# A hybrid decoder step on eight cores: the matrix-memory read-out with tokens on partitions, and a transpose back

## The chip, the cores and the metric

The kernel runs on the 8 cores of one Trainium2 chip. Each core has TensorE (PE) for matrix products, VectorE (DVE), ScalarE (ACT) and GpSimd (POOL) for element work, and SyncE (SP), which issues transfers. The time of an execution is that of its slowest core, in microseconds (us); the times of several executions are given by their median.

## What is computed

One inference step of a one-layer decoder trunk with width 1024: a prompt of 2048 tokens and 8 samples of 8 tokens. One projection of the normalised input feeds three groups: an mLSTM matrix memory (4 heads of 256), a gated short convolution and a cross-attention into 256 memory tokens. Their outputs go through one output projection, a residual and a final norm. The part that the change touches is the mLSTM read-out of a head, for the token t:

```python
num = w_inter[..., None] * einsum('bthd,bhde->bhte', qb, C) + einsum('bhts,bshe->bhte', S, vb)
den = w_inter * einsum('bthd,bhd->bht', qb, n) + sum(S, axis=-1)
h = num / maximum(abs(den), exp(-m_t))[..., None]
C_new = w_C * C + einsum('bhs,bshd,bshe->bhde', w_s, kb, vb)
h = rms_norm(sigmoid(o_pre) * h, g_head) * silu(z_ml)
```

`S` are the decayed causal scores of q and k; `C` and `n` are the state that enters, which is kept as one matrix of 258 columns (`HE`): 256 of C, n, and a zero.

## The kernel before

**Tiling.** Each core owns 256 consecutive prompt tokens and one sample's 8 tokens, 264 columns (`N`) in all, with the features on partitions. The state that enters its tokens is rebuilt from the up to 14 tiles of 128 tokens ahead of them ("pre", `PT` = 14, lines 698 to 729): for each head and tile it projects k and v and adds the outer product to the state in `bank[2]` and `bank[3]` ("state_update", L639). Then come the own tokens' projections ("ft"), the heads' read-outs, the memory attention ("xa_...") and the output projection ("out", 16 half units).

**Number format.** To keep float32 accuracy at a higher rate, a large operand is split into a high part in the fp32r format and a low part, the rest. A product is then three fp32r matmuls, high x high, high x low, low x high (`split_product`, L628 to L632). Small products, those of the sample's 8 tokens above all, are plain float32 matmuls; the trace shows each as two instructions. In its rows the operands are moving, then stationary: `bank<-kvh,xth` moves kvh over the weights xth.

**Order.** A planner (`plan`, L63 to L189) writes one list of jobs, and each engine walks it in the same order and does its own share, kept apart by semaphores. Where a tile's preparation stands in that list follows from `prep`: a transfer by SP, then the high part on ACT (L945 for weights, L964 for x), then the low part on DVE (L1197, L1215) or POOL (L585, `POOL_UNITS`). Results of a job go to a ring of four PSUM banks (`RING`, `ring`, L404): group g uses bank 4 + g % 4, and `begin` (L613) waits until the group four before it has been taken out. Jobs of a head's read-out are laid between the pre tiles of the next head (`steps`, L94); those of head 3, which has no next head, stand in a list written by hand (L112 to L119), between the memory's norm and products ("mem_...", "mk", "mv"), the query units ("qx") and the first output units.

**A head's read-out before.** "turn" (L770) transposes k and v to tokens on partitions; its two 8-row results are copied by DVE (L1451, L1452). "scores" (L789) makes the decayed scores, keys on partitions, for two blocks of keys: 256 and 128 queries. "inter" (L801) multiplies the state with the queries: twice 128 features of C, then n spread over 128 columns (`nbh`, `nbl`, made by ACT at L1042; `nbs` by POOL at L609), so that the denominator stands on every partition; the sample's columns are six float32 products (L815). DVE multiplies each by `w_inter`, spread over partitions (`bcs`, L1472). "intra" (L817) does the same with v and the scores, the row sum by a product with ones (L828, L829), three float32 products for the sample (L831); DVE adds (L1479). "den" (L1484 to L1486) makes the reciprocal, 128x264; "gated" (L1487) applies the output gate and the reciprocal. "square", "norm", "root" and "rows" are the head norm and the gate path. "update" (L837) adds the own tokens' outer product to the state; for the sample two float32 products of 8 rows (L845).

**Norms.** In head 0, the squares of a tile's tokens are summed over tokens' features by DVE and then over partitions by float32 products with ones, one for each tile, two after every second tile ("sum_norms", L621). The own tokens' squares go through eight float32 products (L656 to L662).

## Time and profile before

| | |
|---|---|
| time, median of 3 runs (range) | 719.84 us (717.73 to 720.12) |
| the profiled execution's own time | 719.96 us |
| its span, core 4, the slowest | 718.4 us |
| spans of the cores | 713.7 to 718.4 us |
| PE busy | 704.6 us (98%), 4745 matmuls |
| DVE, ACT, POOL busy | 387.6, 311.8, 178.6 us |
| moved between HBM and the core | 82.75 MB read, 4.26 MB written |

The profile is of one execution, on its slowest core. A matmul's recorded time runs to its modelled end and overlaps the next one's, so the sum over matmuls says less than the distance from one start to the next. An idle stretch of an engine that isn't late for anybody costs nothing. The granted clock is a share of TensorE's full clock.

### The profile page before, as it was taken

How to read it: one execution, taken by the hardware profiler on the slowest of the kernel's cores; microseconds unless marked ns; L12 is line 12 of the kernel's file. 1: busy time of each engine (PE TensorE's matmuls, PEld its weight loads, DVE VectorE, ACT ScalarE, POOL GpSimd, SP SyncE). 2: the span in 40 equal slices, each digit the busy share in tenths (PEclk: the TensorE clock that was granted, in tenths of full speed). 3: DMA queues.
4: the chain of work that ended last, by engine and by line, in shares of the span. 5: the costliest groups of instructions: out<-in, count | busy, mean ns of one | idle time of the engine just before them, and what ended most of it. 6: DMA issues, size and time to landing. Idle time of an engine off the chain costs nothing.

```text
span 718.4 us, 13208 instructions; the slowest of 8 cores (713.7 to 718.4 us)
## 1 busy us (share of the span) xinstructions
PE 704.6 (98%) x4745; PEld 649.4 (90%) x4745; DVE 387.6 (54%) x691; ACT 311.8 (43%) x595; POOL 178.6 (25%) x105
## 2 busy tenths in 40 slices
PE   8999999999999999999999999999999999999994
PEld 7999999999988888898888889889888889988994
DVE  4784646677655353636437263554464438756323
ACT  4745524566443234334413433533234146375451
POOL 3232311100123212015221211532221025332350
PEclk9999999999999999999999999999999999999898
DMA  8433404366823224263321335623222244545551
GB/s 236 157 93 137 147 31 130 91 197 199 191 70 119 59 89 95 52 195 137 138 69 39 115 62 177 227 98 116 89 88 53 88 105 147 151 148 170 155 173 61
DMA packets 27521, 87.87 MB, mean 122 GB/s; under 512 B 3380, under 2 KB 5952, under 8 KB 27328
## 3 DMA queue, kind: packets, MB, share of 16 engines
q1 hardware_dynamic: 27008, 86.98, 40.3%
q8 instruction: 39, 0.64, 0.4%
q14 instruction: 26, 0.21, 0.1%
q10 hardware_dynamic: 448, 0.04, 0.0%
HBM read 82.75 MB, written 4.26 MB: 121 GB/s over the span
## 4 chain that ended last, share of the span: by engine, by line
PE 94%; DMA 2%; DVE 1%; ACT 1%; issue 1%; SPq 0%; DVEq 0%; ACTq 0%
PE bank L630 30%; PE bank L631 29%; PE bank L632 29%; DMA raw_late<-w_all 2%; PE bank L845 1%; PE bank L815 1%; PE bank L831 1%; PE bank L685 1%; PE bank L661 1%; PE bank L625 0%; PE bank L864 0%; PE bank L836 0%; DVE rs L1576 0%; ACT memq L1103 0%; SPq L479 0%
## 5 line engine op out<-in xcount | busy, mean ns | idle before, releaser
L630 PE MATMUL bank<-kvh,xth 128*128 128x512 f32 (+2 forms) x560 | 196.4, 351 | 0.4 <-DVE kvl L1204 0.4
L632 PE MATMUL bank<-kvh,xtl 128*128 128x512 f32 (+2 forms) x560 | 194.3, 347 | 0.0
L631 PE MATMUL bank<-kvl,xth 128*128 128x512 f32 (+2 forms) x560 | 194.3, 347 | 0.0
L568 POOL TENSOR_TENSOR xraw<-xraw,cols 128x1024 f32<-128x1024 f32 x54 | 112.4, 2084 | 283.4 <-DMA xraw<-x_pre 219.3
L632 PEld LDWEIGHTS bank<-kvh,xtl 128*128 128x128 f32 x560 | 105.2, 188 | 13.7
L630 PEld LDWEIGHTS bank<-kvh,xth 128*128 128x128 f32 x560 | 105.4, 188 | 13.4 <-issue 1.2
L631 PEld LDWEIGHTS bank<-kvl,xth 128*128 128x128 f32 x560 | 105.3, 188 | 12.0
L630 PE MATMUL bank<-xnh,sth 128*128 128x264 f32 (+1 forms) x384 | 110.7, 288 | 0.0
L632 PE MATMUL bank<-xnh,stl 128*128 128x264 f32 (+1 forms) x384 | 109.3, 285 | 0.0
L631 PE MATMUL bank<-xnl,sth 128*128 128x264 f32 (+1 forms) x384 | 109.3, 285 | 0.0
L971 ACT ACTIVATE kh<-bank,wcol 128x256 fp32r<-128x256 f32 x42 | 19.9, 475 | 166.7 <-PE bank L632 166.7
L1215 DVE TENSOR_TENSOR xtl<-xraw,xth 128x1024 fp32r<-128x1024 f32 x54 | 68.6, 1271 | 36.7 <-ACT xth L964 34.9
L1197 DVE TENSOR_TENSOR stl<-raw,sth 128x1024 fp32r<-128x1024 f32 x55 | 72.3, 1314 | 28.3 <-ACT sth L945 26.9
L945 ACT ACTIVATE sth<-raw 128x1024 fp32r<-128x1024 f32 x72 | 75.8, 1053 | 14.0 <-PE bank L632 10.5
L1238 DVE SCALAR_TENSOR_TENSOR kl<-bank,wcol,kh 128x256 fp32r<-128x256 f32 x42 | 20.3, 483 | 112.9 <-ACT vh L976 112.9
L630 PEld LDWEIGHTS bank<-xnh,sth 128*128 128x128 f32 x384 | 72.3, 188 | 0.9 <-issue 0.8
L631 PEld LDWEIGHTS bank<-xnl,sth 128*128 128x128 f32 x384 | 72.2, 188 | 0.1
L632 PEld LDWEIGHTS bank<-xnh,stl 128*128 128x128 f32 x384 | 72.1, 188 | 0.0
L964 ACT ACTIVATE xth<-xraw 128x1024 fp32r<-128x1024 f32 x54 | 57.0, 1055 | 10.5 <-POOL xraw L568 10.4
L585 POOL TENSOR_TENSOR stl<-raw,sth 128x1024 fp32r<-128x1024 f32 x17 | 43.2, 2540 | 65.5 <-ACT sth L945 65.5
L630 PE MATMUL bank<-yh,sth 128*128 128x264 f32 x128 | 37.6, 294 | 0.0
L632 PE MATMUL bank<-yh,stl 128*128 128x264 f32 x128 | 37.4, 292 | 0.0
(360 smaller groups left out, 1262.8 us busy)
## 6 DMA issues: line engine op xcount, KB each, us to landing
raw<-w_all SPq DMA_DIRECT2D x87, 512.0 KB, 4.9
xraw<-x_pre SPq DMA_DIRECT2D x56, 512.0 KB, 4.5
bcs<-row_home SPq DMA_DIRECT2D x4, 396.0 KB, 8.1
xo<-x_own SPq DMA_DIRECT2D x2, 532.0 KB, 9.5
xres<-x_own SPq DMA_DIRECT2D x1, 1056.0 KB, 8.8
y_out<-rs SPq DMA_DIRECT2D x4, 264.0 KB, 2.4
c<-C_start SPq DMA_DIRECT2D x4, 258.0 KB, 6.2
C_own_out<-Cf SPq DMA_DIRECT2D x4, 258.0 KB, 4.6
```

The lines of the kernel that those rows point to most:

```text
L568: pool.tensor_tensor(r, r, gmain.unsqueeze(2).broadcast_to([P, KD, P]), ALU.mult).then_inc(S["x_scaled"], 1)
L585: pool.tensor_tensor(lo, raw_of(n), hi.bitcast(F32), ALU.subtract).then_inc(low_done(n)[0], 1)
L630: pe.matmul(out, lhs[0], rhs[0], start=first, stop=False, skip_group_check=True)
L631: pe.matmul(out, lhs[0], rhs[1], start=False, stop=False, skip_group_check=True)
L632: return pe.matmul(out, lhs[1], rhs[0], start=False, stop=last, skip_group_check=True)
L661: m = pe.matmul(out[:, 0:NX], ones[:, :], sqx[:, k, :], start=k == 0, stop=k == KD - 1)
L945: act.activation(halves(n)[0], raw_of(n), ACT.Copy).then_inc(S["w_high"], 1)
L964: act.activation(xth[:, p % 2], xraw[:, p % XRAW], ACT.Copy).then_inc(S["x_high"], 1)
L971: act.activation(kh[:, s, :], of[:, 0:HD], ACT.Identity, scale=wcol[:, i, h:h + 1]).then_inc(S["kv_high"], 1)
L1197: dve.tensor_tensor(lo, raw_of(n), hi.bitcast(F32), ALU.subtract).then_inc(low_done(n)[0], 1)
L1215: dve.tensor_tensor(xtl[:, p % 2], xraw[:, p % XRAW], xth[:, p % 2].bitcast(F32), ALU.subtract).then_inc(S["x_low"], 1)
L1238: dve.scalar_tensor_tensor(kl[:, s, :], of[:, 0:HD], wcol[:, i, h:h + 1], kh[:, s, :].bitcast(F32), ALU.mult, ALU.subtract).then_inc(S["kv ...
```

## The change

The read-out of a head turns round: tokens stand on partitions, features in columns.

- "inter": the queries (128 tokens at a time) are the stationary operand, the state with its 258 columns moves, so the denominator is column 256 and needs no product of its own. The sample: two float32 products with 8 stationary and 258 moving columns. ACT takes the results out with `w_inter` as a scale per partition. `nbh`, `nbl` and `nbs` go.
- "intra": the scores are stationary, v with its ones column moves; token block 0 has one key block, block 1 two. The sample is one fp32r product in which high and low parts are stacked in the rows: 8 rows at each of 0, 32 and 64 (`kws`, `vts`, `wts` with `LAST` = 72 rows, zero between), so that one pass adds up the three partial products. "update" uses the same stacks. ACT and DVE fill them in "turn" and "scores".
- "den" works on 128x3 and divides each token's row on DVE and ACT; the new job "back" transposes the head's result to features on partitions (six transposes), and "gated" reads them out of the bank.
- `w_inter` and the floor `exp(-m)` come as columns by six more small transposes in "own_columns"; `bcs` and `row_home` keep one of three rows, and SP two fewer stores and waits.
- Tile sums: a transpose of the partial sums and a reduction on DVE ("take_norms") take the place of the product with ones. The own squares are first added in pairs by DVE, and four products stay.
- The rows of head 0's weights grow from 520 to 528 columns (`KV_ROW`).
- Head 3's list has a new order, and other weight units have their low parts made on POOL.

```diff
+KV_ROW = 528
...
-POOL_UNITS = {("mk", 0), ("mk", 1), ("mk", 3), ("mv", 1), ("mv", 2), ("qx", 0), ("qx", 2), ("qx", 3), ("w_out", 0, 0), ("w_out", 0, 1),
-              ("w_out", 2, 1), ("w_out", 3, 1), ("w_out", 4, 0), ("w_out", 4, 1), ("w_out", 5, 1), ("w_out", 7, 0)}
+POOL_UNITS = {("mk", 0), ("mk", 1), ("mk", 3), ("mv", 1), ("mv", 2), ("qx", 0), ("qx", 2), ("w_out", 0, 0), ("w_out", 0, 1), ("w_out", 1,
+              1), ("w_out", 2, 1), ("w_out", 3, 0), ("w_out", 3, 1), ("w_out", 4, 0), ("w_out", 4, 1), ("w_out", 6, 0), ("w_out", 6, 1),
+              ("w_out", 7, 0), ("w_out", 7, 1)}
...
-    steps = {1: ["turn"], 2: ["scores"], 4: ["inter"], 5: ["intra"], 6: ["den"], 7: ["gated"], 8: ["square"], 9: ["norm"], 10: ["root"],
+    steps = {1: ["turn"], 2: ["scores"], 4: ["inter"], 5: ["intra"], 6: ["den"], 7: ["back", "gated"], 8: ["square"], 9: ["norm"], 10: ["root"],
              11: ["rows"], 12: ["update"]}
...
-    jobs += [ft("k", h, 0), ("mem_square",), ("last_update", h), ("mem_add",), ("state", h), ft("k", h, 1), ("mem_sum",),
-             ("mem_root",), ft("v", h, 0), ft("v", h, 1), ("y_split", 0), ft("qx", 0), ("turn", h), ("scores", h), ("y_split", 1),
-             ("mem_scale",), ("inter", h), ft("qx", 1), ("out", 0, 0), ("intra", h), ("mem_split",), ft("qx", 2), ("update", h),
-             ("den", h), ("gated", h), ("out", 1, 0), ft("mk", 0), ("square", h), ft("mk", 1), ("xa_scores", 0), ft("mk", 2),
-             ("xa_probs", 0), ("xa_scores", 1), ft("qx", 3), ft("mk", 3), ("xa_turn", 0), ("norm", h), ("xa_probs", 1),
-             ("xa_scores", 2), ("root", h), ft("mv", 0), ("xa_turn", 1), ("out", 2, 0), ("xa_probs", 2), ("xa_scores", 3),
-             ("xa_out", 0), ("rows", h), ("xa_probs", 3), ft("mv", 1), ("xa_out", 1), ("xa_turn", 2), ("xa_turn", 3), ("y_split",
-             2), ("xa_out", 2), ("xa_out", 3), ("y_split", 3), ("y_split", 4), ("out", 3, 0)]
+    jobs += [ft("k", h, 0), ("mem_square",), ("last_update", h), ("mem_add",), ft("k", h, 1), ("state", h), ("mem_sum",), ft("v",
+             h, 0), ft("v", h, 1), ("mem_root",), ("y_split", 0), ft("qx", 0), ("turn", h), ("scores", h), ("mem_scale",),
+             ("y_split", 1), ft("qx", 1), ("inter", h), ("mem_split",), ("out", 0, 0), ("intra", h), ("update", h), ("out", 1, 0),
+             ("den", h), ft("qx", 2), ("back", h), ("gated", h), ft("mk", 0), ("square", h), ft("mk", 1), ("xa_scores", 0),
+             ft("mk", 2), ("xa_probs", 0), ("xa_scores", 1), ft("qx", 3), ft("mk", 3), ("xa_turn", 0), ("xa_probs", 1),
+             ("xa_scores", 2), ("norm", h), ft("mv", 0), ("xa_turn", 1), ("out", 2, 0), ("xa_probs", 2), ("xa_scores", 3),
+             ("xa_out", 0), ("root", h), ("xa_probs", 3), ("rows", h), ft("mv", 1), ("xa_out", 1), ("xa_turn", 2), ("xa_turn", 3),
+             ("y_split", 2), ("xa_out", 2), ("xa_out", 3), ("y_split", 3), ("out", 3, 0), ("y_split", 4)]
...
+    kws, vts = place("kws", [LAST, HD], F32R), place("vts", [LAST, HE], F32R)
...
+    Wt, wts = place("Wt", [P, 3 * P + TS]), place("wts", [LAST, TS], F32R)
...
-                sp.dma_start(row_home[0], negM[:, :]).then_inc(S["rows_kept"], 16)
-                sp.wait_ge(S["own_rows_ready"], 4)
-                sp.dma_start(row_home[1], wi[:, :]).then_inc(S["rows_kept"], 16)
-                sp.wait_ge(S["em_ready"], 1)
-                sp.dma_start(row_home[2], em[:, :]).then_inc(S["rows_kept"], 16)
+                sp.dma_start(row_home, negM[:, :]).then_inc(S["rows_kept"], 16)
...
+            wait(pe, S["norms_taken"], 2 * q)
             for i in (2 * q, 2 * q + 1):
                 pe.wait_ge(S["x_summed"], i + 1)
-                pe.matmul(bank[2][:, 2 * i:2 * i + 2], ssq[:, i % 4, :], ones[:, 0:2], start=True, stop=True,
-                          skip_group_check=True).then_inc(S["x_normed"], 1)
+                pe.transpose(bank[2][:, P * (i % 4):P * (i % 4 + 1)], ssq[:, i % 4, :], ident[:, :]).then_inc(S["x_normed"], 1)
...
-                for i in range(2):
-                    pe.wait_ge(S["own_squared"], i + 1)
-                    for k in range(4 * i, 4 * i + 4):
-                        m = pe.matmul(out[:, 0:NX], ones[:, :], sqx[:, k, :], start=k == 0, stop=k == KD - 1)
+                pe.wait_ge(S["own_added"], 1)
+                for k in range(4):
+                    m = pe.matmul(out[:, 0:NX], ones[:, :], sqx[:, k, :], start=k == 0, stop=k == 3)
...
-                pe.wait_ge(S["nb_ready"], 4 * (h + 1))
-                pe.wait_ge(S["nbs_ready"], h + 1)
                 pe.wait_ge(S["c0_loaded"], 16 * (h + 1))
-                for n in range(3):
-                    out = begin(gs[n])
+                for n in range(2):
+                    out, t = begin(gs[n]), slice(P * n, P * (n + 1))
                     for d in range(2):
-                        c = slice(P * n, P * (n + 1))
-                        lhs = (Ch[:, d, c], Cl[:, d, c]) if n < 2 else (nbh[:, d, :], nbl[:, d, :])
-                        split_product(out[:, 0:OWN], lhs, (qh[:, d, 0:OWN], ql[:, d, 0:OWN]), d == 0, d == 1)
-                    for d in range(2):
-                        lhs = c0[:, d, P * n:P * (n + 1)] if n < 2 else nbs[:, d, :]
-                        m = pe.matmul(out[:, OWN:N], lhs, qs[:, d, :], start=d == 0, stop=d == 1, skip_group_check=True)
+                        m = split_product(out[:, 0:HE], (qh[:, d, t], ql[:, d, t]), (Ch[:, d, :], Cl[:, d, :]), d == 0, d == 1)
                     m.then_inc(filled(gs[n])[0], 1)
+                out = begin(gs[2])
+                for d in range(2):
+                    m = pe.matmul(out[0:TS, 0:HE], qs[:, d, :], c0[:, d, :], start=d == 0, stop=d == 1)
+                m.then_inc(filled(gs[2])[0], 1)
...
-                for n in range(3):
-                    out, c = begin(gs[n]), slice(P * n, P * (n + 1))
-                    for tt, (t, s) in enumerate(((slice(0, OWN), slice(0, OWN)), (slice(P, OWN), slice(OWN, 3 * P)))):
-                        if n < 2:
-                            split_product(out[:, t], (vth[:, tt, c], vtl[:, tt, c]), (swh[:, s], swl[:, s]), tt == 0, tt == 1)
-                        else:
-                            pe.matmul(out[:, t], ones_r[:, :], swh[:, s], start=tt == 0, stop=False, skip_group_check=True)
-                            pe.matmul(out[:, t], ones_r[:, :], swl[:, s], start=False, stop=tt == 1, skip_group_check=True)
-                    lhs = vts[:, c] if n < 2 else ones[0:TS, :]
-                    pe.matmul(out[:, OWN:N], lhs, Wt[0:TS, 3 * P:3 * P + TS], start=True, stop=True,
-                              skip_group_check=True).then_inc(filled(gs[n])[0], 1)
+                for n in range(2):
+                    out = begin(gs[n])
+                    for tt in range(n + 1):
+                        s = slice(P * (n + tt), P * (n + tt + 1))
+                        m = split_product(out[:, 0:HE], (swh[:, s], swl[:, s]), (vth[:, tt, :], vtl[:, tt, :]), tt == 0, tt == n)
+                    m.then_inc(filled(gs[n])[0], 1)
+                out = begin(gs[2])
+                pe.wait_ge(S["sample_low"], 3 * h + 3)
+                pe.matmul(out[0:TS, 0:HE], wts[:, :], vts[:, :], start=True, stop=True).then_inc(filled(gs[2])[0], 1)
+            elif kind == "back":
+
+                h = job[1]
+                for e in range(2):
+                    out, c = begin(gs[e]), slice(P * e, P * (e + 1))
+                    if e == 0:
+                        pe.wait_ge(S["own_divided"], h + 1)
+                        pe.wait_ge(S["num_divided"], 2 * (h + 1))
+                    for n in range(2):
+                        pe.transpose(out[:, P * n:P * (n + 1)], num[:, n, c], ident[:, :])
+                    pe.transpose(out[:, OWN:N], num[0:TS, 2, c], ident[0:TS, 0:TS]).then_inc(filled(gs[e])[0], 1)
...
+                out = ring(gs[2])
+                act.wait_ge(*filled(gs[2]))
+                act.wait_ge(S["stacks_set"], 1)
+                for first in (0, 32):
+                    act.activation(kws[first:first + TS, :], out[0:TS, 0:HD], ACT.Identity, scale=scol[:, H + h:H + h + 1]).then_inc(S["sample_high"], 1)
+                for first in (0, 64):
+                    act.activation(vts[first:first + TS, 0:HD], out[0:TS, HD:2 * HD], ACT.Copy).then_inc(S["sample_high"], 1)
...
+                for first in (0, 32):
+                    act.activation(wts[first:first + TS, :], Wt[0:TS, 3 * P:3 * P + TS], ACT.Copy).then_inc(S["wts_high"], 1)
+            elif kind == "inter":
+                h = job[1]
+                if h:
+                    act.wait_ge(*filled(GROUPS[JOBS.index(("back", h - 1))][1]))
+                for n, rows in enumerate((P, P, TS)):
+                    act.wait_ge(*filled(gs[n]))
+                    act.activation(num[0:rows, n, 0:HE], ring(gs[n])[0:rows, 0:HE], ACT.Identity,
+                                   scale=tcol[0:rows, 0, n, h:h + 1]).then_inc(freed(gs[n]), 1)
+            elif kind == "den":
+                act.wait_ge(S["den_ready"], job[1] + 1)
+                for n, rows in ((0, P), (2, TS)):
+                    act.activation(num[0:rows, n, 0:HD], num[0:rows, n, 0:HD], ACT.Identity, scale=rden[0:rows, n:n + 1]).then_inc(S["num_divided"], 1)
...
+        def take_norms(q):
+
+            dve.wait_ge(S["x_normed"], 2 * q + 2)
+            parts = bank[2][:, :].rearrange("p (i n) -> p i n", i=4)[:, 2 * (q % 2):2 * (q % 2) + 2, :]
+            dve.tensor_reduce(msc[:, 2 * q:2 * q + 2], parts, axis=AX.X, op=ALU.add).then_inc(S["norms_taken"], 2)
...
+            if kind == "own_square":
+                dve.wait_ge(S["own_squared"], 2)
+                dve.tensor_tensor(sqx[:, 0:4, :], sqx[:, 0:4, :], sqx[:, 4:8, :], ALU.add).then_inc(S["own_added"], 1)
...
+            elif kind == "pre" and job[1] == 0 and job[2] % 2 == 0 and job[2]:
+                take_norms(job[2] // 2 - 1)
...
+                dve.wait_ge(S["sample_high"], 4 * (h + 1))
+                dve.scalar_tensor_tensor(kws[64:64 + TS, :], out[0:TS, 0:HD], scol[:, H + h:H + h + 1], kws[0:TS, :].bitcast(F32), ALU.mult,
+                                         ALU.subtract).then_inc(S["sample_low"], 1)
+                dve.tensor_tensor(vts[32:32 + TS, 0:HD], out[0:TS, HD:2 * HD], vts[0:TS, 0:HD].bitcast(F32), ALU.subtract).then_inc(S["sample_low"], 1)
...
+                dve.tensor_tensor(wts[64:64 + TS, :], Wt[0:TS, 3 * P:3 * P + TS], wts[0:TS, :].bitcast(F32), ALU.subtract).then_inc(S["sample_low"], 1)
...
+                    dve.tensor_tensor(num[0:rows, n, 0:HE], ring(gs[n])[0:rows, 0:HE], num[0:rows, n, 0:HE], ALU.add).then_inc(freed(gs[n]), 1)
...
-                then(dve.scalar_tensor_tensor(rd[:, :], num[:, 2, :], -1.0, num[:, 2, :], ALU.mult, ALU.max))
-                then(dve.tensor_tensor(rd[:, :], rd[:, :], bcs[:, 2, :], ALU.max))
-                then(dve.reciprocal(num[:, 2, :], rd[:, :]))
+                wait(dve, S["num_divided"], 2 * h)
+                then(dve.scalar_tensor_tensor(rden[:, :], num[:, :, HD], -1.0, num[:, :, HD], ALU.mult, ALU.max))
+                then(dve.tensor_tensor(rden[:, :], rden[:, :], tcol[:, 1, :, h], ALU.max))
+                dve.reciprocal(rden[:, :], rden[:, :]).then_inc(S["den_ready"], 1)
+                dve.wait_ge(S["den_ready"], h + 1)
+                dve.tensor_scalar(num[:, 1, 0:HD], num[:, 1, 0:HD], rden[:, 1:2], None, ALU.mult).then_inc(S["own_divided"], 1)
             elif kind == "gated":
-                then(dve.scalar_tensor_tensor(hb[:, :, :], tho[:, :, :], 1.0, num[:, 0:2, :], ALU.add, ALU.mult))
-                dve.tensor_tensor(hb[:, :, :], hb[:, :, :], num[:, 2, :].unsqueeze(1).broadcast_to([P, 2, N]), ALU.mult).then_inc(stepped("gated", 0)[0], 1)
+                for e, g in enumerate(GROUPS[JOBS.index(("back", job[1]))]):
+                    dve.wait_ge(*filled(g))
+                    m = dve.scalar_tensor_tensor(hb[:, e, :], tho[:, e, :], 1.0, ring(g)[:, 0:N], ALU.add, ALU.mult)
+                    m.then_inc(freed(g), 1)
+                    dve.wait_ge(freed(g), g // RING + 1)
+                dve.sem_inc(stepped("gated", 0)[0], 1)
```

## Rows read from the trace of the kernel before

**Rows 1.** The page, part 1: engine, busy us, share of the span, instructions.
```profile
PE 704.6 (98%) x4745; PEld 649.4 (90%) x4745; DVE 387.6 (54%) x691; ACT 311.8 (43%) x595; POOL 178.6 (25%) x105
```
**Rows 2.** Waits of PE: who waited for whom, us in total, times, longest.
```profile
PE bank L850 <- DVE memq L1517: 0.9, 1, 0.9
```
**Rows 3.** Busy time by stretch, core 4; after the engines: granted clock, DMA share, GB/s.
```profile
208.00:212.00 4.00, 4.00 (x19) 3.31 (x18) 4.00 (x8) 2.37 (x4) 1.12 (x1) 1.00 0.00 0
661.00:665.50 4.50, 3.55 (x31) 3.10 (x30) 3.19 (x9) 3.62 (x6) 2.36 (x1) 1.00 0.72 190
665.50:672.50 7.00, 7.00 (x33) 7.00 (x34) 4.36 (x6) 2.18 (x3) 0.00 (x0) 0.51 0.58 180
```
**Rows 4.** Cores: span and mean granted clock.
```profile
core 4: 718.4 us, clock 0.992
die 0 (median of its cores): 714.5 us, clock 0.996
die 1 (median of its cores): 714.7 us, clock 0.996
```
**Rows 5.** Timeline of PE, "inter" of head 0: start us, recorded us, instruction, count.
```profile
227.96 0.28 PE L630 MATMUL bank<-qh,Ch 128*128 128x256 f32 x1
...
228.68 0.51 PE L815 MATMUL bank<-qs,c 128*128 128x8 f32 x4
...
231.34 0.48 PE L630 MATMUL bank<-kvh,xth 128*128 128x512 f32 x1
231.66 0.40 PE L631 MATMUL bank<-kvl,xth 128*128 128x512 f32 x1
```
**Rows 6.** Timeline of PE, "intra" of head 0, first start and the start after it.
```profile
237.59 0.28 PE L630 MATMUL bank<-swh,vth 128*128 128x256 f32 x1
...
240.70 0.50 PE L630 MATMUL bank<-kvh,xth 128*128 128x512 f32 x1
```
**Rows 7.** Timeline of PE, "update" of head 0: twelve split matmuls, then the sample's.
```profile
296.34 0.28 PE L630 MATMUL bank<-vth,kwh 128*128 128x258 f32 x1
...
297.88 1.13 PE L845 MATMUL bank<-vts,kws 8*128 8x258 f32 x4
298.94 0.50 PE L630 MATMUL bank<-kvh,xth 128*128 128x512 f32 x1
```
**Rows 8.** Timeline of PE, the sample's scores in the memory attention, first of four.
```profile
629.04 0.60 PE L864 MATMUL bank<-kts,qxs 128*8 128x256 f32 x2
```
**Rows 9.** Timeline of PE, "turn" of head 0, twelve transposes, and the start after it.
```profile
206.38 0.38 PE L779 MATMUL bank<-ident,kTf 128*128 128x128 f32 x2
...
207.62 0.48 PE L630 MATMUL bank<-kvh,xth 128*128 128x512 f32 x1
```
**Rows 10.** Timeline of PE, a pair of tile sums and the own norm, each with its successor.
```profile
26.74 0.50 PE L625 MATMUL bank<-ones,ssq 128*128 128x2 f32 x4
27.10 0.36 PE L630 MATMUL bank<-kvh,xth 128*128 128x256 f32 x1
...
32.94 3.76 PE L661 MATMUL bank<-sqx,ones 128*128 128x266 f32 x16
36.34 0.48 PE L630 MATMUL bank<-kvh,xth 128*128 128x256 f32 x1
```
**Rows 11.** Groups by line and shape, ACT: busy us, mean ns of one, idle before.
```profile
L1138 ACT ACTIVATE ps<-ps,rsum 8x256 f32<-8x256 f32 x4 | 2.0, 493 | 0.0
```
**Rows 12.** Timeline of DVE, low part of tile 4 of head 1.
```profile
219.43 1.23 DVE L1215 TENSOR_TENSOR xtl<-xraw,xth 128x1024 fp32r<-128x1024 f32 x1 [0.39 <-ACT xth L964]
```
**Rows 13.** Timeline of PE, first product of tile 4 of head 1.
```profile
221.75 0.40 PE L630 MATMUL bank<-kvh,xth 128*128 128x512 f32 x1
```
**Rows 14.** Timeline of DVE in head 3: memory scaling, low part of query unit 1.
```profile
606.10 2.28 DVE L1527 TENSOR_TENSOR memT<-memT,tz 128x2048 f32<-128x2048 f32 x1
...
609.40 0.42 DVE L1426 TENSOR_TENSOR qxl<-bank,qxh 128x264 fp32r<-128x264 f32 x1
```
**Rows 15.** Timeline of PE in head 3, first product of "inter".
```profile
601.43 0.39 PE L630 MATMUL bank<-qh,Ch 128*128 128x256 f32 x1
```

74 lines of the change are left out of this document (38 added, 36 removed).

## The prediction

> **What bounds the kernel now.** I read the profile in this order. The table of engines comes first: TensorE is busy 704.6 of 718.4 us, VectorE 54%, ScalarE 43%, GpSimd 25% [rows 1]. The waits of TensorE come next: past the warm-up the longest is 0.9 us [rows 2]. So nothing keeps TensorE waiting, and a microsecond taken out of its instruction stream is a microsecond off the end, for as long as the other engines still deliver in time. The last view is time by stretch with the granted clock. On core 4 the clock stood at 0.51, the lower level of 1.2 GHz, from 665.5 to 672.5 us, right after a stretch in which TensorE was busy 3.55 of 4.5 us [rows 3]. Seven microseconds at half rate cost about 3.5 us, and core 4 is 3.7 to 3.9 us longer than the median core of either die [rows 4]. The profiled execution took 719.96 us, 1.56 more than its span; the median of the runs is 719.84, so it is a typical one, with that fall of the clock in it.
>
> **What a product costs.** In the timeline of TensorE the distance from one start to the next is the price. Six split products of 256 columns take from 227.96 to 228.68, so 0.12 us each [rows 5]. A plain float32 product is recorded as two matmuls and costs far more: two with 258 columns take 1.06 us, 0.53 each [rows 7]. Going back to split products costs another 0.1 us: the first of 512 columns after a float32 group is followed after 0.32 us [rows 5], where twice 0.12 would do.
>
> **The change on TensorE, part by part, per head.** "inter" takes 3.38 us before, from 227.96 to 231.34, for 18 split products and six float32 products of 8 columns [rows 5]. After, it has 12 split products (12 x 0.12 = 1.44), an entry into float32 of 0.1, and two float32 products with 8 stationary and 258 moving columns. Those have no row of their own. Above stands the one of that shape in the memory attention, 0.60 us with its drain [rows 8], so 1.2 for two; below stands 0.24, as if they went at the split rate. I take 1.06, the pair with as many columns [rows 7]. That makes 2.60, and 0.78 is saved (0.64 to 1.6).
>
> "intra" takes 3.11 us, from 237.59 to 240.70 [rows 6], and 0.1 more on leaving float32. After, it is nine split products with the decayed scores standing and v moving, plus one stacked product of 72 rows: 10 x 0.12 = 1.20, and 2.0 is saved. The stacked product is new. If it went at the float32 price, 0.4 less is saved.
>
> "update" takes 2.60 us, from 296.34 to 298.94, and 0.1 on leaving [rows 7]. Its two float32 products become two stacked ones: 14 x 0.12 = 1.68, and 1.02 is saved (nothing, if stacking doesn't leave the float32 price).
>
> "back" is new: four transposes of 128x128 and two of 8 rows. Twelve transposes of the same kind stand between 206.38 and 207.62, 0.10 each [rows 9]; six are 0.62 with the change-over (up to 0.9 if each change of bank waits).
>
> Sum per head: 0.78 + 2.0 + 1.02 - 0.62 = 3.18, four heads 12.7 us.
>
> Outside the heads, the tile sums are seven pairs, each 0.36 us, from 26.74 to 27.10 [rows 10]. Two transposes at 0.10 make 0.2 and a change-over of up to 0.1, so 7 x 0.1 = 0.7 is saved (0.4 to 1.1). The own norm is eight float32 products in 3.40 us, from 32.94 to 36.34 [rows 10]; half of them leave, 1.7 saved. "own_columns" gains six tiny transposes, under 0.1 each by [rows 9]: 0.4 lost. The wider row of head 0's weights changes where products read: I price it at nothing, since products on the old rows already run at 0.12, with 0.5 as the most that it could give. In all 12.7 + 0.7 + 1.7 - 0.4 = 14.7 us.
>
> **What hides the rest.** The tile sums make VectorE wait for TensorE at each even tile of head 0 ("take_norms"); behind that wait stands the low part of a later tile, but that needs a buffer which TensorE leaves only then, so I cost it at nothing. The added sum of squares (about 1.3 us of VectorE for 1064 elements, from the 1.23 of 1024 in [rows 12]) stands ahead of tile 3's low part; the own product that it feeds becomes 1.7 shorter, so TensorE could be late by some tenths there. "inter" moves its eviction to ScalarE, which then waits for TensorE with the high part of a tile two ahead queued behind; that tile has more than a whole tile's time left. "den" loses work on VectorE: its operands shrink from 264 columns to three. GpSimd loses its copy, SP two of three stores and two waits with weight loads queued behind them; both were idle there, so nothing. Five output weights' low parts go to GpSimd and two others back to VectorE; GpSimd works a quarter of the span [rows 1], so nothing, and up to a microsecond if two weights and a sum of squares follow each other at the end.
>
> Tightest is "scores" in heads 0 to 2. The low part of tile 4 is done at 219.43 + 1.23 = 220.66 [rows 12], and TensorE starts that tile at 221.75 [rows 13]: 1.1 us of cover. The change puts two 8x8 copies on ScalarE and one small subtraction on VectorE ahead of it. Eight-row ScalarE work costs up to 0.49 us at 256 columns [rows 11]; the 8x8 ones are cheaper, so I expect 0.5 to 0.7 and no stall. If the cover is gone, each head loses at most about 0.5. The four eight-row copies in "turn" (about 1.6 us) stand ahead of tile 3, whose start lies a tile later; I cost them at nothing, and at 1 us per head if the cover is short.
>
> **Head 3 gives part back.** There TensorE runs close behind VectorE. Before, the big scaling of the memory takes 2.28 us from 606.10, and the low part of query unit 1 comes at 609.40 [rows 14]; its product stands behind "inter". After, that product comes ahead of "inter", and of the four ring banks its own is the one that "intra" takes first. TensorE begins "inter" at 601.43 [rows 15]; put 2.9 (24 x 0.12) for the query unit, 2.6 for "inter" and 2.9 for the first output product after it, and "intra" is reached at 609.8. VectorE, from 606.1 on, has the eight-row work (0.3), the scaling (2.28), a y part (0.7), a weight's low part (1.23) and then that query's low part (0.5): 611.1. A stall of 1.2. Behind it the second scaling-sized pass of the memory (2.3) comes before the additions of "intra", and "update" waits for the bank of the first: about 0.9 more. "back" itself should find its operands ready. That is 2.1 in all, laid end to end with full recorded durations. Neighbours on VectorE overlap in the record by about 0.1 (the scaling of 2.28 from 606.10 is followed before its end), and eight of them stand in this chain, so I take 1.3 off the saving (0, if the units fall better, to 4).
>
> **The sum**: 719.96 - 14.7 + 1.3 = 706.6 with the clock's fall, or 706.6 - 3.5 = 703.1 without one. In the runs before, two of three lie at the profile's time and one 2 us lower, so a fall somewhere among eight cores is the usual case. Shorter plain work leaves the idle stretch at the end of head 3 in place. The likeliest time is **706.6 us**, with the fall on one core.
>
> **The rivals.**
> *No fall of the clock, or no stall in head 3.* For it: the median core of either die had none [rows 4]. 719.96 - 14.7 - 3.5 = 701.8 with neither, 703.1 with the stalls.
> *ScalarE and VectorE become late.* Heads 0 to 2 lose about 0.5 us at "scores" and 1 at "turn" each, head 3 loses 4: 719.96 - 14.7 + 4.5 + 4 = 713.8; half of that is 709.5. Against it: VectorE is half idle.
> *It doesn't do what it says.* If stacked products keep the float32 price, 4 x (1.02 + 0.4) = 5.7 is lost: 706.6 + 5.7 = 712.3.
> *Slower: the clock.* The place is head 3, from "inter" to the first output products, where new idle gaps and six more transposes come together. Each further fall like that of [rows 3] costs 3.5 us; with 13.4 us won, the fourth on one core turns it into a loss: 706.6 + 4 x 3.5 = 720.6, and a fifth 724.1. For it: the fall came after a stretch with gaps [rows 3], near which, by the order of the jobs, the last two "xa_turn" lie, transposes too. Against it: after the twelve transposes of "turn" the clock stood at 1.00, in 208 to 212 us [rows 3], and the median core of either die shows no such fall [rows 4]. The Trainium skill (TensorE: Matmul & The Clock Gate, Part 4: PE-mode transpose) says that transposes don't count as busy time for the clock as matmuls do, which speaks against this change; by it every "back" could bring a fall, and the trace of "turn" doesn't bear that out.
>
> **How the numbers follow.** Forecast 0.60 (703 to 709.5), no fall or no stall 0.20, late engines 0.11, stacking without gain 0.03, clock 0.06. The range takes in 701.8 below, less the open terms (0.5 for the row, 0.8 x 4 for "inter" at its best, taken half), and above 719.96 - 14.7 + 4 = 709.3 with two more microseconds of late engines: 700.0 to 711.5. A measurement of this kernel tells about 0.3%, 2.2 us, from no change. Of the clock's 0.06, half ends within that and half beyond: faster 0.94, same 0.03, slower 0.03.
>
> **What would show it.** TensorE busy near 690 us; "inter" near 2.6, "intra" 1.2, "update" 1.7, "back" 0.6 us per head; the stacked products at 0.12; new waits of TensorE on the query's low part and on the sum of "intra" in head 3. Wrong would be a tile of heads 1 to 3 that starts late after "scores" or "turn", the clock at 0.5 in more than one stretch per core, or stacked products at 0.5.

## The result and the profile after

The changed kernel takes 708.89 us (median of 8 runs, 706.14 to 711.24) against 719.72 for the kernel before; the ratio is 0.9853, with a 95% interval of [0.9834, 0.9873]. That is 10.8 us less, inside the range of 700.0 to 711.5 and 2.3 us above the likeliest time, 706.6. Every ratio here is against the kernel before run beside it, and leaves out executions in a slower state of the chip, such as one of 776.03 us among the eight of the kernel before. The profiled execution took 706.14 us. The busy time of its engines, and then the median span and clock of each die:

```profile
PE 689.3 (98%) x4641; PEld 631.8 (90%) x4641; DVE 387.8 (55%) x699; ACT 325.0 (46%) x623; POOL 179.6 (25%) x104
```

```profile
die 0 (median of its cores): 703.7 us, clock 0.996
die 1 (median of its cores): 703.5 us, clock 0.997
```

TensorE lost 15.3 us of busy time and is 98% busy as before [rows 1]; 3.7 of these 15.3 are the fall of the clock on core 4 before, as core 2 without one was busy 700.9 us there. The median core went from 714.6 [rows 4] to 703.6. No core of this execution fell below the full clock ahead of its last products. In six of the other seven the slowest core stands at 706.9 to 709.7 us with a mean clock of 0.989 to 0.993, like core 4 with its fall before [rows 4], and sets the time, as in the kernel before. In the seventh the slowest core ends at 706.9 us with 0.995; no trace shows why.

The timeline of TensorE on core 2 in the places of [rows 5 to 7, 9, 10]: a pair of tile sums, the own norm, then "inter", "intra", "back" and "update" of head 0, each with the start behind it. Columns are start, recorded time, instruction, count.

```profile
26.53 0.38 PE L621 MATMUL bank<-ident,ssq 128*128 128x128 f32 x2
26.66 0.36 PE L625 MATMUL bank<-kvh,xth 128*128 128x256 f32 x1
...
32.51 1.96 PE L655 MATMUL bank<-sqx,ones 128*128 128x266 f32 x8
34.11 0.47 PE L625 MATMUL bank<-kvh,xth 128*128 128x256 f32 x1
...
225.12 0.28 PE L625 MATMUL bank<-Ch,qh 128*128 128x258 f32 x1
...
226.65 1.04 PE L812 MATMUL bank<-c,qs 128*8 128x258 f32 x4
227.62 0.50 PE L625 MATMUL bank<-kvh,xth 128*128 128x512 f32 x1
...
233.93 0.28 PE L625 MATMUL bank<-vth,swh 128*128 128x258 f32 x1
...
235.02 0.29 PE L827 MATMUL bank<-vts,wts 72*8 72x258 f32 x1
235.14 0.40 PE L625 MATMUL bank<-kvh,xth 128*128 128x512 f32 x1
...
250.46 0.38 PE L837 MATMUL bank<-ident,num 128*128 128x128 f32 x2
250.77 0.22 PE L838 MATMUL bank<-ident,num 8*128 8x8 f32 x1
250.92 0.44 PE L837 MATMUL bank<-ident,num 128*128 128x128 f32 x2
251.29 0.22 PE L838 MATMUL bank<-ident,num 8*128 8x8 f32 x1
251.45 0.39 PE L625 MATMUL bank<-xnh,sth 128*128 128x264 f32 x1
251.68 0.29 PE L626 MATMUL bank<-xnl,sth 128*128 128x264 f32 x1
...
291.88 0.28 PE L625 MATMUL bank<-vth,kwh 128*128 128x258 f32 x1
...
293.33 0.40 PE L851 MATMUL bank<-vts,kws 72*128 72x258 f32 x2
293.57 0.40 PE L625 MATMUL bank<-kvh,xth 128*128 128x512 f32 x1
```

A pair of tile sums takes 0.13 us instead of 0.36, the own norm 1.60 instead of 3.40, "inter" 2.50, "intra" 1.21, "update" 1.69. The stacked product of 72 rows goes at 0.12 us, like any split product. "back" takes 0.99 us, and the first split product behind it is followed after 0.23 instead of 0.12, so 1.1 in all.

The waits of TensorE that answer to [rows 2], past the warm-up and outside the last turns of the memory attention (who waited for whom, us in total, times, longest):

```profile
PE bank L625 <- DVE qxl L1469: 0.9, 2, 0.6
...
PE bank L625 <- DVE yl L1615: 0.7, 1, 0.7
...
PE bank L625 <- DVE num L1522: 0.5, 1, 0.5
...
PE bank L625 <- DVEq L1564: 0.3, 1, 0.3
```

The wait of [rows 2] is there as before, 0.9 us. The last line is the product behind "update" of head 2, which wants a bank that VectorE has not left; nothing else waits in heads 0 to 2. The other three stand in head 3. Its timeline on VectorE, and then the products that waited on TensorE:

```profile
596.88 2.29 DVE L1578 TENSOR_TENSOR memT<-memT,tz 128x2048 f32<-128x2048 f32 x1
599.09 0.70 DVE L1615 TENSOR_TENSOR yl<-y,yh 128x528 fp32r<-128x528 f32 x1
...
600.92 0.42 DVE L1469 TENSOR_TENSOR qxl<-bank,qxh 128x264 fp32r<-128x264 f32 x1
601.34 2.29 DVE L1575 TENSOR_TENSOR meml<-memT,memh 128x2048 fp32r<-128x2048 f32 x1
603.55 1.07 DVE L1522 TENSOR_TENSOR num<-bank,num 128x258 f32<-128x258 f32 x3
```

```profile
598.99 0.28 PE L627 MATMUL bank<-yh,stl 128*128 128x264 f32 x1
599.94 0.36 PE L625 MATMUL bank<-yh,sth 128*128 128x264 f32 x1 [0.67 <-DVE yl L1615]
...
600.63 0.28 PE L627 MATMUL bank<-yh,stl 128*128 128x264 f32 x1
601.49 0.36 PE L625 MATMUL bank<-vth,swh 128*128 128x258 f32 x1 [0.57 <-DVE qxl L1469]
...
603.37 0.28 PE L627 MATMUL bank<-vth,kwl 128*128 128x258 f32 x1
604.11 0.36 PE L625 MATMUL bank<-vth,kwh 128*128 128x258 f32 x1 [0.46 <-DVE num L1522]
```

From start to start these cost 0.95, 0.86 and 0.74 us where 0.12 would do. VectorE has the scaling of the memory, then the low part of y, a weight and the query's low part, and then the memory's second pass, one behind the other; TensorE waits for each thing that stands behind a pass of 2.29 us.

### The profile page after: what moved, and what is told of

Read it like the earlier page. It is cut to its first block, busy times and chain, and to the rows that moved or that the text cites. A ratio compares the mean times of both kernels' runs of the same rounds, so it can differ in the third digit from the quotient of the medians.

```text
span 704.6 us, 13103 instructions; the slowest of 8 cores (702.9 to 704.6 us)
## 1 busy us (share of the span) xinstructions
PE 689.3 (98%) x4641; PEld 631.8 (90%) x4641; DVE 387.8 (55%) x699; ACT 325.0 (46%) x623; POOL 179.6 (25%) x104
## 4 chain that ended last, share of the span: by engine, by line
PE 95%; DVE 2%; issue 1%; ACT 1%; DVEq 0%; ACTq 0%
PE bank L625 30%; PE bank L627 29%; PE bank L626 29%; PE bank L647 2%; PE bank L679 1%; PE bank L812 0%; PE bank L837 0%; DVE yl L1615 0%; PE bank L870 0%; ACT yh L1182 0%; PE bank L842 0%; DVE rs L1627 0%; ACT memq L1126 0%; PE bank L655 0%; PE bank L621 0%
## 5 line engine op out<-in xcount | busy, mean ns | idle before, releaser
L568 POOL TENSOR_TENSOR xraw<-xraw,cols 128x1024 f32<-128x1024 f32 x54 | 108.8, 2018 | 280.4 <-DMA xraw<-x_pre 219.0
L625 PEld LDWEIGHTS bank<-kvh,xth 128*128 128x128 f32 x560 | 105.3, 188 | 13.4 <-issue 1.1
L1244 DVE TENSOR_TENSOR xtl<-xraw,xth 128x1024 fp32r<-128x1024 f32 x54 | 71.4, 1322 | 35.5 <-ACT xth L970 33.8
L1226 DVE TENSOR_TENSOR stl<-raw,sth 128x1024 fp32r<-128x1024 f32 x52 | 68.6, 1321 | 31.2 <-ACT sth L951 29.4
L585 POOL TENSOR_TENSOR stl<-raw,sth 128x1024 fp32r<-128x1024 f32 x20 | 49.6, 2486 | 55.8 <-ACT sth L951 55.8
L625 PE MATMUL bank<-xnh,kvh 128*128 128x264 f32 x128 | 36.9, 288 | 0.0
```

The source lines that it names most:

```text
L568: pool.tensor_tensor(r, r, gmain.unsqueeze(2).broadcast_to([P, KD, P]), ALU.mult).then_inc(S["x_scaled"], 1)
L585: pool.tensor_tensor(lo, raw_of(n), hi.bitcast(F32), ALU.subtract).then_inc(low_done(n)[0], 1)
L625: pe.matmul(out, lhs[0], rhs[0], start=first, stop=False, skip_group_check=True)
L1226: dve.tensor_tensor(lo, raw_of(n), hi.bitcast(F32), ALU.subtract).then_inc(low_done(n)[0], 1)
L1244: dve.tensor_tensor(xtl[:, p % 2], xraw[:, p % XRAW], xth[:, p % 2].bitcast(F32), ALU.subtract).then_inc(S["x_low"], 1)
```

## The experiments

"Distances" below are those between starts of TensorE on a core without a fall of the clock, summed over all products of a kind. The median core of the changed kernel, 703.5 in the expectations, is that of the profiled execution.

**The start alone.** Only the tile sums and the own norm are put into the kernel before:

```diff
-  pe.matmul(bank[2][:, 2*i:2*i+2], ssq[:, i % 4, :], ones[:, 0:2], ...)
+  pe.transpose(bank[2][:, P*(i%4):P*(i%4+1)], ssq[:, i % 4, :], ident[:, :])
...
+  dve.tensor_tensor(sqx[:, 0:4, :], sqx[:, 0:4, :], sqx[:, 4:8, :], ALU.add)
```

> The kernel before with the start of the change alone: tile sums by transpose and the own norm's halves added ahead of its product; the heads are those of before. Theory, from the distances between TensorE's starts in the changed kernel's trace: seven pairs of tile sums lose 1.6 us and the own norm 1.8 us, 3.4 us in all: ratio to the kernel before 0.9953. Rival, the terms of the prediction: 0.7 + 1.7 = 2.4 us, ratio 0.9967. A third: the sums' waits on VectorE eat it, ratio 1.000.

Measured: ratio 0.9944 [0.9926, 0.9962]; the distances lose 1.6 us in the tile sums and 1.8 in the own norm. The first theory's 0.9953 lies in the interval and the other two, 0.9967 and 1.000, do not. The prediction's term of 0.7 for the tile sums was too small: it charged 0.2 us for a pair of transposes and up to 0.1 for the change-over, and a pair takes 0.13 to 0.19 in all.

**The format of the stacked products.**

```diff
-  pe.matmul(out[0:TS, 0:HE], wts[:, :], vts[:, :], ...)
+  pe.matmul(out[0:TS, 0:HE], wts[:, :].bitcast(F32), vts[:, :].bitcast(F32), ...)
...
-  pe.matmul(out[:, 0:HE], kws[:, c], vts[:, :], ...)
+  pe.matmul(out[:, 0:HE], kws[:, c].bitcast(F32), vts[:, :].bitcast(F32), ...)
```

> The changed kernel with its stacked 72-row products read as plain float32 instead of split format; operands, copies and shapes are the same. Theory: stacking is worth the format's price. Plain products of 258 columns took 0.53 us each in the kernel before, stacked ones 0.12 in the changed one; one in "intra" and two in "update" make 3 x 0.41, with the 0.1 us that going back to split products costs twice, 1.4 us per head, 5.7 us in four: median core 703.5 + 5.7 = 709.2 us, ratio 0.993. Rival: the price hangs on the rows or the waits behind it, not on the format: median core within 1 us of 703.5.

Measured: 711.25 us, ratio 0.9901 [0.9874, 0.9929], median core 707.5 to 707.9. So the format has a price of its own, as the theory said, but of 3.9 us, not 5.7. TensorE's timeline, "intra" and "update" of head 0:

```profile
233.80 0.60 PE L827 MATMUL bank<-vts,wts 72*8 72x258 f32 x2
234.33 0.50 PE L625 MATMUL bank<-kvh,xth 128*128 128x512 f32 x1
...
292.55 1.03 PE L851 MATMUL bank<-vts,kws 72*128 72x258 f32 x4
293.23 0.58 PE L625 MATMUL bank<-kvh,xth 128*128 128x512 f32 x1
```

The one product of "intra" takes 0.53 us, but the two of "update" take 0.68 together, 0.34 each, where the same two took 1.06 with eight rows [rows 7]. So the format alone does not set the price. In heads 2 and 3 the longer product hides in the wait at "update".

**The row pitch.**

```diff
-KV_ROW = 528
+KV_ROW = 520
```

> The changed kernel with the rows of head 0's weights back at 520 elements instead of 528; nothing else. Theory: the pitch moves nothing, as split products ran at 0.12 us on either: median core 703.5 us, ratio 0.985. Rival: the wider row is worth up to 0.5 us in the products of head 0: median core 704.0 us.

Measured: 708.39 us, ratio 0.9841 [0.9827, 0.9855], and the distances of the products with those weights are 0.3 us shorter in sum, not longer. The pitch gives nothing, as priced.

**"back" grouped.**

```diff
-  for e in range(2):
-      out, c = begin(gs[e]), slice(P * e, P * (e + 1))
...
-      for n in range(2):
-          pe.transpose(out[:, P * n:P * (n + 1)], num[:, n, c], ident[:, :])
-      pe.transpose(out[:, OWN:N], num[0:TS, 2, c], ident[0:TS, 0:TS])...
+  outs = [begin(gs[0]), begin(gs[1])]
...
+  for e, out in enumerate(outs):
+      for n in range(2):
+          pe.transpose(out[:, P * n:P * (n + 1)], num[:, n, P * e:P * (e + 1)], ident[:, :])
+  for e, out in enumerate(outs):
+      pe.transpose(out[:, OWN:N], num[0:TS, 2, P * e:P * (e + 1)], ident[0:TS, 0:TS])...
```

> The changed kernel with the six transposes of "back" in another order: the four of 128x128 first, the two of eight rows last; the same operands and banks. In the changed kernel a "back" takes 0.99 us (0.31 for the first pair, 0.16 for the first one of eight rows, 0.36 for the second pair, 0.16), against 0.62 predicted. Theory: the change between operands of 128 rows and of eight is what costs, as the second pair, which follows eight rows, is 0.05 us longer than the first and 0.14 longer than two back to back (0.22 in "turn"); grouped it falls to about 0.75 us, 1.0 us in four heads: median core 703.5 - 1.0 = 702.5 us. Rival: an eight-row transpose costs 0.16 us wherever it stands, or the change of bank does: 0.9 us or more, median core within 0.4 of 703.5.

Measured: 707.34 us, ratio 0.9828 [0.9804, 0.9851]. "back" of head 0 on TensorE:

```profile
249.04 0.60 PE L836 MATMUL bank<-ident,num 128*128 128x128 f32 x4
249.57 0.29 PE L838 MATMUL bank<-ident,num 8*128 8x8 f32 x2
249.79 0.39 PE L625 MATMUL bank<-xnh,sth 128*128 128x264 f32 x1
```

It takes 0.75 us instead of 0.99, in each of the four heads: 0.97 us by the distances, and the undisturbed cores end at 701.7 to 702.4. The theory holds to the tenth. The grouped order changes the bank more often, not less, so the bank is not what cost: the changes between 128 and eight rows did.

**More transposes.**

```diff
   for n in range(2):
-      pe.transpose(out[:, P * n:P * (n + 1)], num[:, n, c], ident[:, :])
+      for again in range(3):
+          pe.transpose(out[:, P * n:P * (n + 1)], num[:, n, c], ident[:, :])
```

> The changed kernel with each of the four 128x128 transposes of "back" issued three times over into the same place; nothing else. Theory: a transpose is TensorE work like any other and costs 0.11 us, as in "turn": eight more per head make 0.87 us, 3.5 us in four heads, with the clock of heads 0 to 2 at 1.00 behind "back" as before: median core 703.5 + 3.5 = 707.0 us. Rival, the clock: transposes don't keep TensorE's clock up (the Trainium skill, TensorE: Matmul & The Clock Gate, Part 4: PE-mode transpose), and twelve 128x128 ones in a row beside two of eight rows bring a fall of 3.5 us behind a "back" that six did not bring; one such fall gives 710.5 us, four 721 us.

Measured: 711.51 us, ratio 0.9886 [0.9845, 0.9927], median core 706.8 to 708.2; "back" takes 1.86 us, 0.87 more for eight more transposes, 0.11 each. Time by stretch with the granted clock (after the engines) around and behind "back" of head 0, core 1:

```profile
249.50:252.00 2.50, 2.50 (x21) 2.12 (x20) 1.27 (x5) 1.78 (x4) 0.00 (x0) 1.00 0.64 211
252.00:256.00 4.00, 4.00 (x30) 3.79 (x30) 2.04 (x4) 0.94 (x2) 2.78 (x1) 1.00 0.02 5
```

The clock stays at its upper level, and no core of that execution fell anywhere before the end. The rule on transposes (the Trainium skill, TensorE: Matmul & The Clock Gate, Part 4: PE-mode transpose) doesn't show in this execution, in fourteen transposes in a row. In the other three executions five of 24 cores have a mean clock of 0.993 or less; where they fell no trace shows.

**Head 3 in the old order.** GpSimd's list of weights is that of the kernel before too.

```diff
...
-  ("scores", h), ("mem_scale",), ("y_split", 1), ft("qx", 1), ("inter", h), ("mem_split",), ("out", 0, 0), ("intra", h), ("update", h),
-  ("out", 1, 0), ("den", h), ft("qx", 2), ("back", h), ("gated", h), ...
+  ("scores", h), ("y_split", 1), ("mem_scale",), ("inter", h), ft("qx", 1), ("out", 0, 0), ("intra", h), ("mem_split",), ft("qx", 2),
+  ("update", h), ("den", h), ("out", 1, 0), ("back", h), ("gated", h), ...
```

> The changed kernel with head 3 in the order of the kernel before (its list of weights for GpSimd too), and "back" put behind the second output product. What the trace of the changed kernel shows in head 3: TensorE waits 0.9 us inside the first output product (low part of y), 0.8 us at "intra" (low part of query unit 1) and 0.6 us at "update" (first sum of "intra"), 2.3 us in all. Theory: these waits belong to the new order, which leads query unit 1's product past "inter" and the memory's scaling past the low part of y. With the old order they go, and the old order's own waits stay (1.05 us in the row sum of head 3, where the new one has 0.34): median core 703.5 - 2.3 + 0.7 = 701.9 us, ratio to the kernel before 0.983. Rival: the new order is needed, because the read-out now has a step (the sum, its division, two transposes) that TensorE would wait for in the old one; it would wait for "back" by about the division, the scaling of the memory and its copy, 2 to 4 us: median core 704.5 to 706 us, ratio 0.987 to 0.989.

Measured: 713.19 us, ratio 0.9929 [0.9906, 0.9953]. The rival wins, and by more than it said: the median core of the profiled execution is at 708.6 us, where it gave 704.5 to 706. The two longest waits on core 0:

```profile
PE bank L836 <- ACT num L1116: 1.9, 1, 1.9
PE bank L624 <- DVEq L1510: 1.8, 1, 1.8
```

"back" waits 1.9 us for the division, as the rival said. Query unit 1, behind "inter" again, waits 1.8 us for the bank of "scores", which VectorE leaves late (L1510 frees it); that the new order moves it past "inter" cures just this. And the clock fell to 0.5 behind one of these waits on all eight cores: at 596 us on two, between 613 and 616 us on seven. So the new order, with waits of its own, is worth 3.3 us by the distances outside the fall, and more with it.

**Can the waits of head 3 be ordered away?** Four orders were tried. First only the low part of y, ahead of the scaling:

```diff
-  ("scores", h), ("mem_scale",), ("y_split", 1), ft("qx", 1), ...
+  ("scores", h), ("y_split", 1), ("mem_scale",), ft("qx", 1), ...
```

> The changed kernel with the low part of y put ahead of the scaling of the memory in head 3's order; nothing else. Theory: VectorE has the same work in front of query unit 1's low part either way, so the 0.9 us wait inside the first output product goes and the 0.8 us wait at "intra" grows by as much: median core 703.5 us, within 0.3. Rival: each wait is its own, and TensorE gains the 0.9 us: 702.6 us.

Measured: 710.51 us, ratio 0.9871 [0.985, 0.9892]. The waits on core 0 in head 3:

```profile
PE bank L625 <- DVE qxl L1469: 1.7, 1, 1.7
PE bank L625 <- DVE num L1522: 1.1, 1, 1.1
```

The wait on y is gone, and those behind it have grown from 0.6 and 0.5 to 1.7 and 1.1: the first output product, "intra" and "update" together are 0.8 us longer. The wait moved, as the theory said, and those 0.8 us were lost on top; the median core is at 704.7 to 705.1 us, not within 0.3 of 703.5. VectorE now waits 0.25 us for ScalarE ahead of the low part of y and 0.61 us ahead of the memory's second pass, since the scaling starts later. Then the memory's work behind the query unit:

```diff
-  ("mem_scale",), ("y_split", 1), ft("qx", 1), ("inter", h), ("mem_split",), ("out", 0, 0), ("intra", h), ("update", h), ...
+  ("y_split", 1), ft("qx", 1), ("mem_scale",), ("inter", h), ("out", 0, 0), ("intra", h), ("update", h), ("mem_split",), ...
```

> The changed kernel with the memory's work later in head 3: the low part of y first, then query unit 1, then the scaling, and the splitting of the memory behind "update". Theory: the scaling (2.29 us of VectorE) is what both waits stood behind, and there are 8 us between the end of the memory's split and its first use at 610.5 us. All three waits (0.9, 0.8 and 0.6 us) go: median core 703.5 - 2.3 = 701.2 us, ratio about 0.981. Rival: VectorE is full between "intra" and the memory's keys, and the time comes back at "back" or at the first key product, which then waits for the memory's low part: median core 703.5 us or above.

Measured: 709.30 us, ratio 0.9863 [0.9842, 0.9884]. The first output product is 1.4 us shorter, and then "back" waits 1.9 us for the division, one of the two places that the rival named. The timeline of GpSimd and VectorE there:

```profile
600.16 3.77 POOL L585 TENSOR_TENSOR stl<-raw,sth 128x1024 fp32r<-128x1024 f32 x1 [9.72 <-ACT sth L951]
...
604.83 2.40 POOL L585 TENSOR_TENSOR stl<-raw,sth 128x1024 fp32r<-128x1024 f32 x1 [0.89 <-ACT sth L951]
605.91 3.46 DVE L1575 TENSOR_TENSOR meml<-memT,memh 128x2048 fp32r<-128x2048 f32 x1 [0.62 <-DVE c L1562]
```

The memory's second pass took 3.46 us instead of 2.29, since GpSimd was at a weight's low part when it began, with 1.32 of its 2.40 us to go. The first line is the other way round: GpSimd began 0.77 us into VectorE's scaling (599.39 to 601.68) and took 3.77 us, the scaling its usual 2.29. "den" stood behind it. With "den" ahead of "update":

```diff
-  ("intra", h), ("update", h), ("mem_split",), ("out", 1, 0), ("den", h), ft("qx", 2), ("back", h), ...
+  ("intra", h), ("den", h), ("update", h), ("mem_split",), ("out", 1, 0), ft("qx", 2), ("back", h), ...
```

> The order of the run with the memory's work later, with the divisor ("den") ahead of "update" as well, so that it no longer stands behind the splitting of the memory. In that run the splitting took VectorE 3.46 us beside GpSimd's work on a weight, where it took 2.29 in the changed kernel, the divisor stood behind it and TensorE waited 1.9 us at "back". Theory: the wait at "back" goes, and of the changed kernel's three waits 0.9 us is left: median core 703.5 - 1.4 = 702.1 us. Rival: VectorE is as late one step on, and the first key product of the memory waits for the memory's low part by as much as "back" did: median core 703.5 us or above.

Measured: 710.05 us, ratio 0.9866 [0.9843, 0.989]. The division is in time, but ScalarE waited 4.55 us for it, with the memory's copy and two weights queued behind, and TensorE then waited for those weights' low parts on GpSimd (core 2):

```profile
PE bank L625 <- POOL stl L585: 2.8, 2, 2.5
```

The longer of these waits is at the first key product of the memory: the rival's place, but for another operand than it said.

Last, ScalarE's copy of the memory as a job of its own ("mem_high") ahead of "den", together with the grouped transposes:

```diff
-  ("intra", h), ("den", h), ("update", h), ("mem_split",), ...
+  ("intra", h), ("mem_high",), ("den", h), ("update", h), ("mem_split",), ...
```

> Grouped transposes in "back" (worth 1.0 us in four heads), with head 3 in this order: the low part of y, query unit 1, the scaling of the memory, "inter", "intra", ScalarE's copy of the memory, "den", "update", VectorE's low part of the memory. Against the run with the divisor early this takes ScalarE's copy out of the wait for the divisor, behind which it and the copies of two weights stood (ScalarE idle 4.55 us, then TensorE 2.8 us late for GpSimd's low parts of those weights). Theory: of the changed kernel's waits in head 3 (0.9, 0.8, 0.6 us) 0.9 is left, and "back" and the first key product find their operands: median core 703.5 - 1.0 - 1.4 = 701.1 us, ratio about 0.980. Rival: GpSimd's low part of the first key weight and VectorE's low part of the memory run side by side and slow each other (3.65 and 3.46 us where alone they take 2.40 and 2.29), and the first key product waits for them by 1.5 us or more: median core 702.5 us or above, and a wait of that length brings a fall of the clock on several cores.

Measured: 708.04 us, ratio 0.9842 [0.9829, 0.9856]; the best cores end at 701.6 us, where grouped transposes alone had 701.7. "back" finds its operands; the wait is one step on, at the first key product of the memory (core 1):

```profile
PE bank L625 <- DVE meml L1575: 1.4, 1, 1.4
```

That is the rival's wait. The falls of the clock that it forecast are not behind it: from 600 to 640 us all eight cores stayed at 1.00, and four fell behind the last turns of the memory attention, at 652 to 655 us.

So in head 3 the passes of VectorE over the memory found no room: in each of the four orders TensorE waits 1.4 us or more for what stands last, for the query, the division, GpSimd's weights or the memory itself. The gains of 1.4 to 2.3 us expected of three of them did not come, and no order that was tried is better than the changed kernel's by more than 0.1 us on an undisturbed core. Whether some other division of labour would be was not tried.

**The clock in the last turns.** With grouped transposes, 11 of the 32 cores of four executions had a mean clock of 0.993 or less. In the profiled one the fall stood between 652 and 659 us on four cores, behind the last two "xa_turn". Some products of no use are put ahead of the transposes there; their result is overwritten:

```diff
   out = begin(gs[0])
+  for again in range((0, 0, 5, 3)[h]):
+      pe.matmul(out[:, 0:NM], kth[:, 0, 0:P], kth[:, 0, :], start=True, stop=True)
```

> The kernel with grouped transposes, and in the memory attention's last two turns a few products of no use ahead of the transposes (five and three products of 256 columns, 0.6 and 0.36 us, overwritten afterwards). There TensorE waits 0.6 us for the low part of a value unit and 0.4 us for a copy, on every core, and on some cores, in most executions, the clock stands at 0.50 for 4 to 8 us right behind, which costs 2 to 4 us. Theory: the idle gaps bring the fall; filled, the products cost next to nothing, as they stand where TensorE waits, and the fall goes: no core below a clock of 0.994, slowest core about 703 us instead of 705.8, run 704.5 to 705.5 us. Rival: the transposes or the load of the whole stretch bring it, not the gaps: as many cores fall as without, and the time is that of grouped transposes, 707.3 us, or up to 1 us more for the products.

Measured: 705.67 us, ratio 0.9821 [0.9804, 0.9839]. Time by stretch on core 4, first with grouped transposes alone, then with the gaps filled:

```profile
650.00:652.00 2.00, 1.08 (x8) 0.88 (x9) 1.39 (x4) 1.17 (x3) 2.00 (x1) 1.00 0.00 0
652.00:656.00 4.00, 4.00 (x21) 4.00 (x21) 1.87 (x5) 1.94 (x3) 2.28 (x2) 0.52 0.87 252
```

```profile
650.00:652.00 2.00, 1.41 (x11) 1.18 (x11) 0.95 (x4) 1.40 (x3) 1.80 (x1) 1.00 0.71 113
652.00:656.00 4.00, 4.00 (x35) 4.00 (x36) 3.29 (x6) 2.87 (x4) 2.05 (x1) 1.00 1.00 392
```

The same kernel once more:

> The same kernel as the run with filled gaps, for one more look at the clock of each core: by the theory none of eight cores falls behind the last turns, by the rival one to five do.

Measured: 705.38 us. In six executions, 48 cores, the lowest mean clock is 0.995; the kernel before, beside it on the same chip, had a core at 0.993 or less in six of seven. On core 4 the first of the two waits (0.58 us) is gone; the second, for a copy, is 0.59 us instead of 0.36. The products take 1.14 us, of which the waits hide about half, so an undisturbed core ends later than without them; the slowest core ends at 703.8 to 704.8 us instead of 705.6 to 706.0. The theory holds for the falls; that the products cost next to nothing does not hold. How much time this saves is less sure: grouped and filled runs are of two chips, and against the kernel before on the same chip the ratio goes from 0.9828 to 0.9821, well inside the intervals. This version has the lowest time of the study: 1.8% below the kernel before, and with its two steps 0.3% below the changed kernel by the ratios, whose intervals overlap by 0.0005.

A wait alone does not settle where the clock falls. In the profiled executions, waits of 1.7 to 2.5 us in head 3 had a fall right behind them on one core (y first), three (memory late), five (divisor early) and all eight (old order); the 1.4 us of the last order and the three waits of the changed kernel (0.67, 0.57 and 0.46 us) on none. What decides on which core it falls stays open, and so does whether the filled wait itself or the shift of all that follows it kept the clock up.

## Why the prediction was right, and where it was off

The direction, the range and the mechanism were right: what leaves TensorE's stream leaves the end. Two sizes, "back" and the stalls of head 3, were too small by 3.3 us together, and errors the other way ("inter", the tile sums) hid a part of it. By terms (us saved over all four heads, predicted, then by the distances on core 0 after and core 2 before):

| term | predicted | measured |
|---|---|---|
| "inter" | 3.1 | 3.4 |
| "intra" | 8.0 | 7.8 |
| "update" | 4.1 | 3.9 |
| "back" | -2.5 | -4.3 |
| tile sums | 0.7 | 1.6 |
| own norm | 1.7 | 1.8 |
| own_columns | -0.4 | -0.3 |
| stalls | -1.3 | -2.8 |
| sum | 13.4 | 11.1 |

- *Products.* The price per product from [rows 5 to 8] held for "inter", "intra" and "update" to 0.3 us in four heads. The pair of float32 products in "inter" was unknown between 0.24 and 1.2; it took 0.97, and 1.06 was taken.
- *"back"* failed in its price. "Six are 0.62 with the change-over", from twelve like ones in [rows 9], ended at 0.9 in the prediction; it is 0.99 and 0.1 more on the product behind. The twelve of "turn" all have 128 rows. Here two of eight rows stand in between, and the grouped run shows that the change of rows cost 0.24 of it.
- *Tile sums* failed the other way: the 0.1 of change-over that was charged to every pair is not there, and two transposes take 0.13 us, not 0.2. The first product behind a pair is followed after 0.20 us, before the change as after it.
- *Head 3* was mis-sized. Both stalls that were named are there, on the query's low part (0.86 from start to start) and on the first sum of "intra" (0.74). A third, of 0.95 on the low part of y, was missed: the order moves the memory's scaling past "y_split 1", and the text saw that part in VectorE's queue but not that the first output product needs it halfway. It adds nothing to the sum, though, as TensorE reaches "intra" that much earlier without it; with y first the wait only moved. Less the 0.12 that each product takes anyway, the three cost 2.2 us. The prediction worked out 2.1 for this chain and then took 1.3, for overlaps of VectorE's records; that discount was wrong. "update" of head 2 adds 0.5, the sample's scores 0.2, and head 3's row sum gives 0.7 back; small pieces make up the rest of the 2.8.
- *What was costed at nothing*: scores and turn in heads 0 to 2, the added sum of squares, the tile sums' wait and the row pitch cost nothing, as the waits and the pitch run show.
- *The rivals.* Stacked products leave the float32 price (3.9 us come back with it). ScalarE and VectorE were late in head 3, and by half a microsecond behind "update" of head 2. A fall of 7 us has the price named (705.7 us on core 4 of the grouped run, where cores without one end at 701.7 to 702.4). The trigger named beside it, transposes, finds no support in the run with three times as many, and the run with products in the last turns keeps all transposes there and has no fall. Where a trace has a fall, it stands behind waits of TensorE: before [rows 3], and at 652 to 661 us on three cores of the run with rows of 520, which is the changed kernel in all else; that is at the last turns of the memory attention, and not in the place that the rival named, head 3 from "inter" to the first output products. The profiled execution of the changed kernel has no fall and took 706.14 us, where the rival "no fall" gave 703.1: that it meets the forecast's 706.6 is luck, as there the larger stalls and "back" stand in for the fall. For the same reason the 689.3 us of TensorE's busy time meet the "near 690".

The runs' median is 2.3 us above the forecast, as the table has it: 0.8 by the terms of work (mostly "back" against the tile sums) and 1.5 by stalls. The fall of the clock on one core, which the forecast kept, stayed in most executions.
